# Softmax denominators on 32-row strips, and masks of the third attention pattern multiplied by DVE

## The diff under test

The mask columns of the third pattern become 0 and 1 in place of -30000 and 0; TensorE skips the mask matmul for these 8 blocks, and DVE multiplies `PT` by the mask in place. The denominators of all 24 blocks of a head gather in one bank of `pden`: for each of four sets of 128 queries (residue mod 4, laid out by residue mod 16) a matmul with 32 columns of ones writes its own 32 partitions. Sums are issued for two blocks at a time. ScalarE inverts one 128 x 512 tile per head (`rec`); SyncE stores four rows of it to DRAM and loads them back spread over 128 partitions (`recB`). `accN` is ordered by residue mod 16. Values come five blocks behind the scores in place of three, with nine `PT` buffers in place of six.

```diff
-NP = 6
+NP = 9
+LAG = 5
+SUM_BLOCKS = 2
...
+def masked_before(n):
+    return sum(BLOCKS[k % N_BLOCKS]["d"] == 16 for k in range(n))
...
+def residues(t, block, j):
+    if block["d"] == 1:
+        return t[:].rearrange("p (m j r) -> p j r m", j=4, r=4)[:, j]
+    return t[:, 128 * j:128 * j + 128]
+
+def residue_sums(t, block, j):
+    rows = t[32 * j:32 * j + 32, :]
+    if block["d"] == 1:
+        g = block["group"]
+        return rows.rearrange("p (r m) -> p r m", r=4)[:, :, 32 * g:32 * g + 32]
+    return rows[:, 128 * block["r"]:128 * block["r"] + 128]
...
+        def sp_spread_rec(h, hd):
+            h.wait_ge(s_reD, hd + 1)
+            h.dma_start(out=RS[hd], in_=rec[0:128:32, :]).then_inc(d_rec, 16)
+            h.wait_ge(d_rec, 16 * (hd + 1))
+            if hd >= 2:
+                h.wait_ge(s_nD, 4 * (hd - 1))
+            h.dma_start(out=recB[hd % 2][:], in_=RS[hd].rearrange("j c -> (j c)").partition_broadcast(128)
+                        ).then_inc(d_recB, 16)
...
             for hd in range(8):
+                if hd >= 1:
+                    sp_spread_rec(h, hd - 1)
                 if hd + 1 < 8:
                     sp_load_head(h, hd + 1)
...
+            sp_spread_rec(h, 7)
             h.wait_ge(s_pv, 8 * N_BLOCKS)
...
-                    h.tensor_tensor(out=mixA[:, hd - 1, :], in0=accN[(hd - 1) % 2][:], in1=gaT[:],
-                                    op=ALU.mult).then_inc(s_mixA, 1)
+                    h.tensor_tensor(out=mixA[:, hd - 1, :].rearrange("p (m r) -> p m r", r=16),
+                                    in0=accN[(hd - 1) % 2][:].rearrange("p (r m) -> p m r", r=16),
+                                    in1=gaT[:].rearrange("p (m r) -> p m r", r=16), op=ALU.mult).then_inc(s_mixA, 1)
...
-            h.matmul(psc[n % NPS][:], lhsT=ident[:], rhs=mk[:, block["mask"]:block["mask"] + 512], start=True, stop=False)
+            masked = block["d"] != 16
+            if masked:
+                h.matmul(psc[n % NPS][:], lhsT=ident[:], rhs=mk[:, block["mask"]:block["mask"] + 512], start=True,
+                         stop=False)
...
-            h.wait_ge(s_pt, n + 1)
+            if block["d"] == 16:
+                h.wait_ge(s_mk, masked_before(n) + 1)
+            else:
+                h.wait_ge(s_pt, n + 1)
...
-            h.matmul(den[:], lhsT=ones[:], rhs=PT[n % NP][:], start=block["first"], stop=block["last"]).then_inc(s_pv, 1)
...
+        def pe_sums(h, hd, b):
+            n = N_BLOCKS * hd + b
+            block = BLOCKS[b]
+            if b == 0 and hd >= 2:
+                h.wait_ge(s_lnD, hd - 1)
+            for j in range(4):
+                m = h.matmul(residue_sums(pden[hd % 2], block, j), lhsT=ones[:, 0:32], rhs=residues(PT[n % NP], block, j),
+                             start=b == 0, stop=b == N_BLOCKS - 1)
+            m.then_inc(s_pv, 1)
...
-                if n >= 3:
-                    pe_values(h, (n - 3) // N_BLOCKS, (n - 3) % N_BLOCKS)
+                if n >= LAG:
+                    hd, b = (n - LAG) // N_BLOCKS, (n - LAG) % N_BLOCKS
+                    pe_values(h, hd, b)
+                    if b % SUM_BLOCKS == SUM_BLOCKS - 1:
+                        for k in range(SUM_BLOCKS):
+                            pe_sums(h, hd, b - SUM_BLOCKS + 1 + k)
...
+                if n >= N_BLOCKS and n % N_BLOCKS == 7:
+                    hd = n // N_BLOCKS - 1
+                    h.wait_ge(s_pv, N_BLOCKS * (hd + 1))
+                    if hd >= 1:
+                        h.wait_ge(d_rec, 16 * hd)
+                    h.activation(out=rec[:], in_=pden[hd % 2][:], func=AF.Ln).then_inc(s_lnD, 1)
+                    h.wait_ge(s_lnD, hd + 1)
+                    h.activation(out=rec[:], in_=rec[:], func=AF.Exp, scale=-1.0).then_inc(s_reD, 1)
...
+        def dve_mask(h, n):
+            mask = BLOCKS[n % N_BLOCKS]["mask"]
+            h.wait_ge(s_pt, n + 1)
+            if n < N_BLOCKS:
+                h.wait_ge(d_mk, 16)
+            h.tensor_tensor(out=PT[n % NP][:], in0=PT[n % NP][:], in1=mk[:, mask:mask + 512], op=ALU.mult).then_inc(s_mk, 1)
...
-                if n >= N_BLOCKS + 6 and (n - 6) % N_BLOCKS < 4:
-                    hd, part = (n - 6) // N_BLOCKS - 1, (n - 6) % N_BLOCKS
+                if n >= N_BLOCKS + 16 and (n - 16) % N_BLOCKS < 4:
+                    hd, part = (n - 16) // N_BLOCKS - 1, (n - 16) % N_BLOCKS
                     cols = slice(512 * part, 512 * part + 512)
-                    h.wait_ge(s_reD, 4 * hd + part + 1)
+                    h.wait_ge(d_recB, 16 * (hd + 1))
...
-    return ((m - 1.0) * 30000.0).astype(BF)
+    m[:, 1024:] = (m[:, 1024:] - 1.0) * 30000.0
+    return m.astype(BF)
```

More of the change, by code:

```diff
@@ L263, in build @@
     US = D("US", [32, 128, 1024], BF16, kind="Internal")
+    RS = D("RS", [8, 4, 512], F32, kind="Internal")
     with ExitStack() as st:
@@ L333, in build @@
                 accN = SBn(s2, "accN", 2, [128, NT], F32)
-                accD1 = SB(s2, "accD1", [128, NT], F32)
+                recB1 = SB(s2, "recB1", [128, NT], F32)
                 gaT = SB(s2, "gaT", [128, NT], BF16)
@@ L342, in build @@
                 qT0 = SB(s2, "qT0", [128, NT], BF16)
-                accD0 = SB(s2, "accD0", [128, NT], F32)
+                recB0 = SB(s2, "recB0", [128, NT], F32)
                 VB = [VB0, SB(s2, "VB1", [128, 37, 256], BF16)]
@@ L346, in build @@
                 qT = [qT0, SB(s2, "qT1", [128, NT], BF16)]
-                accD = [accD0, accD1]
+                recB = [recB0, recB1]
+                rec = SB(s2, "rec", [128, 512], F32)
                 psc = PSn(s2, "psc", NPS, [128, 512], F32)
@@ L380, in build @@
         d_ga = sem("d_ga")
+        d_rec = sem("d_rec")
+        d_recB = sem("d_recB")
         d_TB = [sem("d_TB%d" % i) for i in range(2)]
@@ L411, in build @@
         s_pt = sem("s_pt")
+        s_mk = sem("s_mk")
+        s_num = sem("s_num")
         s_pv = sem("s_pv")
         s_aN = sem("s_aN")
-        s_aD = sem("s_aD")
         s_lnD = sem("s_lnD")
@@ L899, in pe_scores @@
                 m = h.matmul(columns(psc[n % NPS], p), lhsT=kT[sl][:, k0:k0 + 127 * d + 1:d],
-                             rhs=queries(qT[sl], q16, p), start=False, stop=last)
+                             rhs=queries(qT[sl], q16, p), start=not masked and k == 0, stop=last)
                 if last:
@@ L909, in pe_wait_group @@
             h.wait_ge(s_aN, n + 1)
-            h.wait_ge(s_aD, n + 1)
         def v_tile(hd, v):
@@ L922, in pe_values @@
             bank = block["group"] % 2
-            num, den = pnum[bank], pden[bank]
-            h.wait_ge(s_pt, n + 1)
+            num = pnum[bank]
+            if block["d"] == 16:
+                h.wait_ge(s_mk, masked_before(n) + 1)
+            else:
+                h.wait_ge(s_pt, n + 1)
             if hd % 2 == 0:
@@ L935, in pe_values @@
             for k, p in enumerate(block["pieces"]):
-                h.matmul(columns(num, p), lhsT=v_tile(hd, p["v"]), rhs=columns(PT[n % NP], p),
-                         start=block["first"] and k == 0, stop=block["last"] and k == len(block["pieces"]) - 1)
-            h.matmul(den[:], lhsT=ones[:], rhs=PT[n % NP][:], start=block["first"], stop=block["last"]).then_inc(s_pv, 1)
+                last = block["last"] and k == len(block["pieces"]) - 1
+                m = h.matmul(columns(num, p), lhsT=v_tile(hd, p["v"]), rhs=columns(PT[n % NP], p),
+                             start=block["first"] and k == 0, stop=last)
+                if last:
+                    m.then_inc(s_num, 1)
+        def pe_sums(h, hd, b):
[7 more added lines that the diff above has]
+            m.then_inc(s_pv, 1)
         def pe_program(h):
@@ L950, in pe_program @@
             h.wait_ge(s_rot, N_QK)
-            for n in range(8 * N_BLOCKS + 3):
+            for n in range(8 * N_BLOCKS + LAG):
                 if n < 8 * N_BLOCKS:
                     pe_scores(h, n // N_BLOCKS, n % N_BLOCKS)
-                if n >= 3:
-                    pe_values(h, (n - 3) // N_BLOCKS, (n - 3) % N_BLOCKS)
+                if n >= LAG:
[4 more added lines that the diff above has]
+                            pe_sums(h, hd, b - SUM_BLOCKS + 1 + k)
             h.wait_ge(s_aN, 8 * N_GROUPS)
-            h.wait_ge(s_aD, 8 * N_GROUPS)
+            h.wait_ge(s_lnD, 8)
             for i, (col, step, tile, k_tiles) in enumerate(SLICES):
@@ L1069, in act_program @@
             act_proj(h)
-            for n in range(8 * N_BLOCKS + 9):
-                hd, b = n // N_BLOCKS, n % N_BLOCKS
+            for n in range(8 * N_BLOCKS + 8):
                 if n < 8 * N_BLOCKS:
@@ L1196, in dve_group @@
             group, d, r = BLOCKS[b]["group"], BLOCKS[b]["d"], BLOCKS[b]["r"]
-            aN, aD = accN[hd % 2], accD[hd % 2]
-            bank = group % 2
-            h.wait_ge(s_pv, N_BLOCKS * hd + b + 1)
+            aN, num = accN[hd % 2], pnum[group % 2]
             done = N_GROUPS * hd + group
+            h.wait_ge(s_num, done + 1)
             if d == 1:
```

(27 more changed lines are left out.)

## The program it belongs to

```python
DILATED_PATTERNS = ((128, 1), (512, 4), (2048, 16))
...
    scores = jnp.einsum('brnqhd,brnkhd->brnhqk', qblk, kb).astype(jnp.float32) * scale
    ...
    valid = (jnp.abs(rel) <= half)[None] & ((key_pos >= 0) & (key_pos < L))[:, None, :]
    scores = jnp.where(valid[None, None, :, None, :, :], scores, -jnp.inf)
    m = jnp.max(scores, axis=-1, keepdims=True)
    p = jnp.exp(scores - m)
    s = jnp.sum(p, axis=-1, keepdims=True)
    o = jnp.einsum('brnhqk,brnkhd->brnqhd', p / s, vb.astype(jnp.float32))
    lse = (m + jnp.log(s))[..., 0].transpose(0, 1, 2, 4, 3)
...
    w = jax.nn.softmax(jnp.stack(lses, axis=0), axis=0)
    return jnp.einsum('pbsh,pbshd->bshd', w, jnp.stack(outs, axis=0))
...
    attn = attn * jax.nn.silu(g_a.astype(jnp.float32))
```

## Baseline

| | before |
|---|---|
| median of 3 runs | 1570.51 us |
| profiled execution, its own time | 1566.48 us |
| its span, slowest core | 1564.6 us |
| busy, whole span: PE / DVE / ACT / POOL | 1460.5 / 620.1 / 520.3 / 419.9 us |
| 20 us of attention (1140 to 1160 us): PE / DVE / ACT / POOL busy | 18.52 / 13.79 / 15.67 / 5.25 us |
| the same 20 us: granted clock, DMA share, GB/s | 1.00, 0.72, 205 |

### Profiler output for the unedited kernel

How to read it: one execution, slowest core, us unless ns; L and a number is a source line. 1 busy time by engine, 2 the same in 40 slices (tenths; PEclk the granted TensorE clock), 3 DMA queues, 4 the chain that set the end, 5 groups by cost and what they waited for, 6 DMA issues and landing times.

```text
span 1564.6 us, 23659 instructions; the slowest of 8 cores (1545.8 to 1564.6 us)
## 1 busy us (share of the span) xinstructions
PE 1460.5 (93%) x7425; PEld 713.1 (46%) x7556; DVE 620.1 (40%) x816; ACT 520.3 (33%) x851; POOL 419.9 (27%) x313
## 2 busy tenths in 40 slices
PE   0999899989999999999999999988999899899999
PEld 0344344434444444444444455545666544344444
DVE  2663243252270333333320488815666625112211
ACT  2352342331452444444431222245777600000000
POOL 2231210220220666666660233303343210100000
PEclk9999999999999999999999999998999999999999
DMA  9676756234734223223336423269775495975554
GB/s 205 199 218 212 135 173 192 67 135 148 143 115 105 60 63 74 62 68 75 75 87 156 108 85 91 58 204 261 225 196 198 158 253 93 173 190 160 151 154 142
DMA packets 148500, 221.66 MB, mean 142 GB/s; under 512 B 10720, under 2 KB 112736, under 8 KB 137568
## 3 DMA queue, kind: packets, MB, share of 16 engines
q1 hardware_dynamic: 126224, 177.68, 36.3%
q0 software_dynamic: 22160, 42.47, 17.2%
HBM read 203.86 MB, written 58.72 MB: 168 GB/s over the span
## 4 chain that ended last, share of the span: by engine, by line
PE 73%; DMA 9%; DVE 5%; ACT 5%; issue 3%; POOL 3%; SPq 1%; ACTq 0%; DVEq 0%; POOLq 0%
PE ps_pacc L815 37%; PE ps_py L988 12%; PE ps_pacc L811 8%; PE ps_po L972 5%; DMA sb_xr<-x_own 3%; DMA sb_xq<-x_t 3%; DVE sb_sqb L1097 2%; POOL sb_xacc L683 2%; PE ps_pnum L936 2%; ACT sb_sqb L1004 2%; PE ps_psc L899 2%; PE ps_pden L938 2%; PE ps_psc L895 2%; DMA VR<-sb_ot 1%; DVE sb_hTb L1108 1%
## 5 line engine op out<-in xcount | busy, mean ns | idle before, releaser
L815 PE MATMUL ps_pacc<-sb_hTa,sb_wbf 128*128 128x512 bf16 x2505 | 562.3, 380 | 3.0 <-issue 0.2
L815 PEld LDWEIGHTS ps_pacc<-sb_hTa,sb_wbf 128*128 128x128 bf16 x2560 | 251.0, 98 | 304.5 <-issue 5.8
L815 PE MATMUL ps_pacc<-sb_hTb,sb_wbf 128*128 128x512 bf16 x753 | 169.3, 381 | 0.8
L683 POOL TENSOR_TENSOR sb_xacc<-sb_xacc,sb_sqb 128x512 f32<-128x512 f32 x70 | 88.6, 1265 | 172.7 <-DVE sb_sqb L1097 172.6
L696 POOL TENSOR_TENSOR sb_ot<-sb_t 32x512 bf16<-32x512 f32 x80 | 100.5, 1256 | 113.1 <-DVE sb_t L1191 112.7
L988 PE MATMUL ps_py<-sb_wo,sb_mixA 128*128 128x512 bf16 x503 | 120.7, 380 | 10.3 <-DVE sb_yo L1248 8.2
L1078 ACT ACTIVATE sb_PT<-ps_psc 128x512 bf16<-128x512 f32 x192 | 110.6, 596 | 46.9 <-PE ps_psc L899 46.9
L811 PE MATMUL ps_pacc<-sb_wbf,sb_hTa 128*128 128x512 bf16 x512 | 116.7, 391 | 6.8 <-DVE sb_hTa L1108 6.8
L988 PE MATMUL ps_py<-sb_wo,sb_mixF 128*128 128x512 bf16 x501 | 121.0, 382 | 0.5
L1248 DVE TENSOR_TENSOR sb_yo<-ps_py,sb_xr 128x512 f32<-128x512 f32 x64 | 44.3, 692 | 188.5 <-PE ps_py L988 123.0
L815 PEld LDWEIGHTS ps_pacc<-sb_hTb,sb_wbf 128*128 128x128 bf16 x768 | 75.6, 98 | 92.9 <-issue 3.4
(11 more groups left out here) (88 smaller groups left out, 1597.0 us busy)
## 6 DMA issues: line engine op xcount, KB each, us to landing
sb_xq<-x_t SPq DMA_DIRECT2D x40, 1024.0 KB, 11.0
sb_wbf<-w_in POOLq DMA_DIRECT2D x32, 1024.0 KB, 10.2
sb_xr<-x_own SPq DMA_DIRECT2D x64, 256.0 KB, 3.5
y<-sb_yo SPq DMA_DIRECT2D x64, 256.0 KB, 2.5
VR<-sb_ot SPq DMA_DIRECT2D x64, 128.0 KB, 4.4
KS<-sb_ot SPq DMA_DIRECT2D x64, 128.0 KB, 2.0
US<-sb_ug SPq DMA_DIRECT2D x64, 128.0 KB, 1.9
sb_kT<-KS SPq DMA_DIRECT2D x8, 1024.0 KB, 6.4
```

The source lines that it names most:

```text
L683: h.tensor_tensor(out=xacc[block % 2][:], in0=xacc[block % 2][:], in1=sqb[m % 2][:, 0, :], op=ALU.add).then_inc(s_xa, 1)
L815: m = h.matmul(pacc[a][:], lhsT=wbf[:, sl, c, 128 * it.sub:128 * it.sub + 128], rhs=src[:, c, :], start=c == 0, stop=c == 15)
```

## Timing with the edit

The kernel now needs 1.9% more time.

The changed kernel takes 1603.70 us (median of 5) where the kernel before takes 1570.51 us: the ratio is 1.0192, with a 95% interval of 1.0163 to 1.0220. By that ratio it is slower by 30 us, clear of noise, though the interval leaves open whether by more than 2%; 28 us faster was forecast. (The ratios leave out executions in which a die ran at a lowered clock.)

A forecast was written before the change was run, and what follows sets the result against it. The prediction took TensorE to bound the attention stage, with small waits. Its terms, 14 + 18 + 4 - 8 = 28 us off 1570.5, gave 1542 us, with 1520 to 1564 holding it 8 times in 10.

The forecast's parts named there:

- DVE swaps the denominators' copies and sums for the multiplications, off the path: In attention, DVE's mask multiplications replace its copies and sums of denominators without lengthening the path; no time counted.
- The masks leave TensorE: In attention, the masks of eight blocks of 24 leave TensorE: 64 x 0.219 = 14 us off.
- The sums on 32 rows: Denominators on TensorE as four matmuls on 32 rows each: a bit under half of 42 us goes, some 18 us.
- New waits of 1 us a head: Reciprocals return by two transfers, before gate product and rearranged queries on GpSimd: about 1 us a head, 8 us added.
- The longer lag: In attention, the longer lag takes away waits on ScalarE's exponential: perhaps 4 us off.
- 22.7 us a head: Attention's length read from the chain: about 181.7 us for 192 blocks, 0.947 us each.
- The floor that it named: After the change ScalarE is the floor of attention: 0.596 us a block, 14.3 us a head.
- The way to no gain that was named: In attention, four matmuls run one after another at old cost and broadcasts stall each head 3 us: 1576 us.

## Looking back

### Why the prediction was wrong

**The main cause of the slowdown is that DVE's multiplications by the mask are held by GpSimd.** They take 0.43 us by themselves, but up to 5.21 us when GpSimd runs: each of the 14 masks, of 64, that began during a GpSimd instruction ended only some 0.3 us after it, so an instruction that reads two tiles from SBUF makes hardly any headway until then. Two in a row took 9.21 us beside the gate product and the rearranging of the queries. The values matmuls stand in line behind them, then ScalarE, and the granted clock falls to 0.74 in such a stretch. TensorE waited 28.8 us for the masks, and a head took 28.3 us where it had taken 23.0. The runs: the kernel before with the masks on DVE alone was 3.2% slower (1617.46 us); the changed kernel with the masks put back on TensorE fell from 1.019 to 1.008 of before, though TensorE got 14 us of matmuls back; and with only GpSimd's two instructions cut into eight each, the longest mask fell to 1.09 us, TensorE's wait for masks from 28.8 to 3.4 us and the ratio to 1.010. So 14 us (in pieces) to 17 us (masks back) of the 30 came back once the hold was gone, in the second case with 14 us of matmuls to pay again; with the masks on TensorE, what was then left above the time before is the reciprocals' return trip, told below. The Trainium skill, page "GPSIMD Engine Reference", section "8. Key points", says that GpSimd shares its SBUF interfaces with VectorE and that they contend when a DVE instruction runs in a 2-port mode or has two SBUF inputs. The trace agrees: an addition with one of its inputs in PSUM took its usual 1.05 us in the middle of a GpSimd copy, and the mask after it waited for that copy's end.

The step that failed is therefore "DVE swaps the denominators' copies and sums for the multiplications, off the path". The swap looked cheap by busy time. What was swapped, though, read PSUM and could run beside GpSimd, and what came reads SBUF twice and stands between the exponential and the values. Two groups of the kernel before that went (800 to 1320 us; total us, mean ns):

```profile
L1214 DVE TENSOR_TENSOR sb_accD<-ps_pden,sb_accD 128x512 f32<-128x512 f32 x32 | 33.8, 1055 | 0.0
L1206 DVE COPY sb_accD<-ps_pden 128x512 f32<-128x512 f32 x32 | 21.9, 683 | 0.0
```

The trace of the kernel before had the sign of it in the projection stage, where DVE adds two SBUF tiles beside GpSimd's sums; its line there, minimum, median and maximum in ns:

```profile
L1097 DVE TENSOR_TENSOR sb_sqb<-sb_sqb x70: 680/1312/1771, 11.6 to 453.3; 128x512 f32<-128x512 f32 x70
```

The same 512 columns take 0.68 us alone and 1.31 us as a rule. The prediction never asked what runs on GpSimd while the masks are due.

**The masks leave TensorE: 14 us off.** The matmuls did go, as reckoned, but with DVE in their place this part alone, put into the kernel before, cost 50 us net.

**The sums on 32 rows: 18 us off. Mis-sized; they gained nothing.** The prediction took "a bit under half" of 42 us. The four strips do run side by side in part: the eight matmuls of two blocks, 1024 columns, take 0.23 us where full speed on 128 rows takes 0.44, near the half that was counted on. But going over from full matmuls to them adds about 0.1 us, and in the first pattern, which reads every sixteenth column of a bf16 tile, the eight take 0.56 us; with columns in a row, same size and same targets, they took 0.23 us there too. With the masks put back on TensorE, two whole blocks step by about 1.67 us in the second and third patterns and 2.01 us in the first, against 1.74 to 1.80 us in the kernel before: about 0.1 us saved in each of 8 pairs a head and 0.23 us lost in each of 4, so nothing gained. The Trainium skill, page "SBUF — State Buffer", section "Door 1: The DMA port swizzle", gives lines of 16 bytes in SBUF and a penalty for each access that comes to a new line, so 8 bf16 elements of stride at most for free; sixteen elements are 32 bytes, and the measurement agrees as far as it goes: 0.56 us against 0.23 us in a row, and no other stride was run.

**New waits of 1 us a head: 8 us on. The direction was right, the size was not.** The reciprocals were to come back at about 1 us a head. With the masks on TensorE, leaving the return trip out took the kernel from 1.008 to 0.995 of before, 21 us of 1564 and two and a half times the term. The prediction priced the trip by a load of 6.4 us; but the trip is a chain on one queue: an 8 KB store that took from 1.7 to 8.5 us among the other loads, the 1 MB load, DVE's product, the gate product (5.2 us, where 4.1 us were assumed, since it now reads in steps: in the old order it took 4.06 us even with the masks on DVE), the queries. SyncE issues the next head's keys behind it. Turning that order did not help (1.008 either way): the wait for the queries' load went, but the reciprocals stayed as late and TensorE waited for the rearranged queries instead. In the change itself this price overlaps with the held masks, so the two do not add up; the change without the trip but with its masks on DVE was not run.

**The longer lag: 4 us off. More came off, and by which change is open.** The lag was not run by itself. Without the trip and with the masks on TensorE, TensorE was busy 20.00 us of 20 and a head took 21.4 us, where a head of the kernel before took 23.0. As the sums gain nothing there, waits of 1.6 us a head are gone, 13 us in eight heads. What went is above all TensorE's wait for the exponentials, which that run no longer shows. The wait in the kernel before (1055 to 1360 us), and its timeline at such a place (L1084 and L1086 are the two halves of an inversion):

```profile
PE ps_pnum L936 <- ACT sb_PT L1078: 8.1, 14, 0.9
```

```profile
1111.32 0.58 ACT L1078 ACTIVATE sb_PT<-ps_psc 128x512 bf16<-128x512 f32 x1
...
1111.79 0.62 ACT L1084 ACTIVATE sb_accD<-sb_accD 128x512 f32<-128x512 f32 x1
...
1112.36 0.38 PE L936 MATMUL ps_pnum<-sb_PT,sb_VB 128*128 128x128 bf16 x3 [0.73 <-ACT sb_PT L1078]
...
1112.50 0.63 ACT L1086 ACTIVATE sb_accD<-sb_accD 128x512 f32<-128x512 f32 x1
...
1113.04 2.04 ACT L1078 ACTIVATE sb_PT<-ps_psc 128x512 bf16<-128x512 f32 x4
```

ScalarE inverted four tiles of denominators a head, one between each two exponentials, so that exponentials there came 1.7 us apart (1111.32 to 1113.04) while TensorE does a block in 0.87. The change leaves one such tile a head. The prediction gave that no term, and no run separates it from the longer lag.

The prediction had read 22.7 us a head from a chain that held 184 blocks and took them for 192; that it came close to the 23.0 us of a head is luck. The floor that it named, ScalarE's 14.3 us a head, was never near: TensorE's own work, with all masks on it, was 21.4 us a head, and 8 mask matmuls of 0.219 us less would leave 19.6.

**The way to no gain that was named, 1576 us,** held in part: the matmuls gained nothing, and the trip cost 21 us where that way took 24. With the masks put back on TensorE the kernel took 1577.68 us, 1.008 of before; that this is near 1576 is chance, because 1576 still counted 14 us for masks that are gone. The larger part, the held masks, was not among the rivals.

### What to carry to other kernels

Before work moves to DVE, look where its operands lie and what GpSimd does at that moment: an instruction with both inputs in SBUF can last as long as a whole GpSimd instruction, and one such hold on the path (up to 4.8 us) costs more than the matmul it replaced (0.22 us). Cutting the long GpSimd instructions up shortens the hold, at a price: here about half of the loss came back, and GpSimd took 90.8 us in place of 74.3. Minimum, median and maximum of a line tell what its mean hides. A trip through DRAM is to be priced as a chain in a busy queue, store, load, and all that waits behind them, not by the landing time of one load.

### What the runs showed of the hardware

Eight sums on strips of 32 columns, 128 columns each, took 0.23 us, or 0.56 us when they read every sixteenth column; going over from full matmuls to them added about 0.1 us. A store of 8 KB took from 1.7 to 8.5 us, longest where the next head's loads had been issued ahead of it. A DVE instruction with two inputs in SBUF that began during a GpSimd instruction ended some 0.3 us after it (14 of 14 masks); one that began in the same hundredth as the GpSimd instruction and got ahead kept its 0.42 us, and GpSimd took 4.36 us in place of 4.06.
